# Interleaving GpSimd's row gathers with weight splits in a two-layer hybrid decoder step, and shifting some weight quarters to the mLSTM's load

**Profiler page.** One profiled execution on the slowest core, in us unless ns is written; L12 is line 12 of the kernel. 1 busy time (PEld: TensorE's weight loads), 2 busy tenths in 40 slices (PEclk: granted clock), 3 DMA queues, 4 the chain that ended last, 5 costly groups with the idle time before them and its releaser, 6 DMA issues.

```text
span 3268.5 us, 55571 instructions
## 1 busy us (share of the span) xinstructions
PE 2790.2 (85%) x21122; PEld 2659.2 (81%) x21122; DVE 1338.1 (41%) x2586; ACT 952.7 (29%) x1731; POOL 1084.3 (33%) x829
## 2 busy tenths in 40 slices
PE   3999978878978779999979997887889686998996
PEld 3989967877967769899978996777689575998996
DVE  4059445432333344343332791663032434441534
ACT  3222232222232243233332222221122222422331
POOL 2424322363321223144433342224433212332442
PEclk9999978889978879999989998887899777899998
DMA  3334521354441342333333344224536116232332
GB/s 140 111 93 116 163 60 55 107 169 149 119 142 49 86 135 69 101 94 92 92 104 111 96 115 145 64 64 135 154 125 200 49 50 168 61 97 88 88 92 88
DMA packets 179773, 346.26 MB, mean 106 GB/s; under 512 B 20928, under 2 KB 38096, under 8 KB 175104
## 3 DMA queue, kind: packets, MB, share of 16 engines
q1 hardware_dynamic: 155456, 285.44, 30.2%
q10 hardware_dynamic: 17856, 33.02, 2.9%
q0 software_dynamic: 6272, 25.17, 2.3%
HBM read 294.42 MB, written 49.14 MB: 105 GB/s over the span
## 4 chain that ended last, share of the span: by engine, by line
PE 73%; DVE 11%; DMA 4%; ACT 4%; issue 2%; SPq 2%; POOL 2%; DVEq 1%; ACTq 0%; POOLq 0%
PE gp L1017 58%; PE gp L1384 2%; DVE xl L1433 2%; DMA raw<-in_w_in 1%; PE pC L1306 1%; PE pC L1224 1%; PE pC L1328 1%; PE pC L1274 1%; POOL wl L646 1%; DVE on L1457 1%; POOL sl L655 1%; PE pD L1097 1%; PE pD L1099 1%; PE pA L1102 1%; DVE sl L2011 1%
## 5 line engine op out<-in xcount | busy, mean ns | idle before, releaser
L646 POOL TENSOR_TENSOR wl<-raw,wh 128x512 fp32r<-128x512 f32 x752 | 1015.4, 1355 | 2036.3 <-ACT wh L711 2017.9
L1017 PE MATMUL gp<-xh,wh 128*128 128x260 f32 x6016 | 1264.4, 292 | 120.0 <-POOL wl L646 63.1
L1017 PE MATMUL gp<-xl,wh 128*128 128x260 f32 x6016 | 1239.7, 288 | 0.0
L1017 PE MATMUL gp<-xh,wl 128*128 128x260 f32 x6016 | 1238.1, 288 | 0.0
L1017 PEld LDWEIGHTS gp<-xh,wh 128*128 128x128 f32 x6016 | 964.1, 196 | 134.3 <-issue 95.4
L1017 PEld LDWEIGHTS gp<-xl,wh 128*128 128x128 f32 x6016 | 958.4, 195 | 0.0
L1017 PEld LDWEIGHTS gp<-xh,wl 128*128 128x128 f32 x6016 | 955.6, 194 | 0.0
L711 ACT ACTIVATE wh<-raw 128x512 fp32r<-128x512 f32 x752 | 470.0, 631 | 1553.7 <-PE gp L1017 1453.1
L2040 DVE TENSOR_TENSOR ub<-ub,sl 128x520 f32<-128x520 f32 x32 | 32.4, 1014 | 223.8 <-ACT ub L993 223.8
L1818 DVE MAX8 sl<-sl 40x8 f32<-40x1025 f32 x64 | 78.1, 1221 | 22.5 <-DMA sl<-tmp_scores 11.4
L1820 DVE FIND_INDEX8 sl<-sl 40x8 uint32<-40x1025 f32 x64 | 77.5, 1211 | 0.0
(11 more groups left out here) (404 smaller groups left out, 2586.2 us busy)
## 6 DMA issues: line engine op xcount, KB each, us to landing
raw<-in_w_in SPq DMA_DIRECT2D x496, 256.0 KB, 3.1
raw<-in_w_out SPq DMA_DIRECT2D x128, 256.0 KB, 3.0
raw<-in_w_gate SPq DMA_DIRECT2D x128, 256.0 KB, 2.9
out_u<-ub ACTq DMA_DIRECT2D x124, 260.0 KB, 2.1
sl<-out_u SPq DMA_DIRECT2D x28, 1040.0 KB, 11.1
sl<-tmp_usr SPq DMA_DIRECT2D x24, 256.0 KB, 7.4
h<-in_x SPq DMA_DIRECT2D x4, 1040.0 KB, 8.3
tmp_mix<-sl SPq DMA_DIRECT2D x4, 1040.0 KB, 4.2
```

The costliest lines, as they stand in the source:

```text
L646: pool.tensor_tensor(wl[s][:, :, :], raw[s][:, :, :], wh[s][:, :, :].bitcast(F32), ALU.subtract)\
L1017: last = pe.matmul(gp[q][:, j, 0:HALF], w[s][:, k, :], x[:, k0 + k, j, :], start=(start and k == 0 and w is wh and x is xh), stop=(stop an ...
```

**Starting point.**

- median of 3 runs: 3266.6 us (3259.87 to 3281.06)
- profiled execution: 3270.31 us, span 3268.5 us
- TensorE busy: 2790.2 us (85%), mean granted clock 0.907
- GpSimd busy: 1084.3 us (33%)
- VectorE, ScalarE busy: 1338.1 us (41%), 952.7 us (29%)
- chain of waits, by engine: PE 73%, VectorE 11%, DMA 4%, ScalarE 4%, GpSimd 2%

**Reference program.**

```python
def mixer_layer(h, ...):
    c = split_cols(rmsnorm(h, g_norm) @ w_in)          # 2048 -> 7.9k columns
    a_o = attend(a_q, a_k, a_v, a_iq, a_ik, a_iw)      # sparse attention
    r_o, ret_s = retention(rope(r_q), rope(r_k), r_v, ret_s)
    m_o, m_c, m_n, m_m = mlstm(silu(conv(m_q, m_k)), m_v, i_pre, log_f, ...)
    g_o, gla_s = gla(g_q, g_k, g_v, log_a, gla_s)
    mixed = concat([a_o * silu(a_z), r_out * silu(r_z), m_out * silu(m_z), g_out * silu(g_z)])
    h = h + mixed @ w_out
    h = h + sigmoid(h @ ple_gw) * (pl @ ple_w)

def dsa_sample(q, k, v, qi, ki, wi, cache_k, cache_v, cache_kidx, page_table):
    idx = indexer_select(qi, wi, ki_all, qpos, 256)    # top 256 of 2049 per sample token
    ksel = cache_k[layer, page[idx // 128], idx % 128] # 256 rows of 512 floats per token
    vsel = cache_v[layer, page[idx // 128], idx % 128]
    return sparse_softmax(q, ksel, vsel, valid)
```

**Modification.** GpSimd's 16 key gathers and 16 value gathers each ran in one block, with the 12 splits of As.rows between the blocks. Now GpSimd goes through 4 gathers, then some splits (points As.r0 to As.r6 with 2, 2, 2, 1, 2, 3 and 3 quarters), and so on through both sets. Only GpSimd visits the new points; for the other engines As.rows is now the sum of 16 quarters (15 in the seven points, 1 in As.rows itself). As.pt goes from 10 quarters to 2, As.idx from 60 to 52, and M.kq from 4 to 11. Through the list's own bounds, M.tiles goes from 0 to 8 quarters and Ms.num, which ends where the input projection ends, from 8 to 5.

```diff
-... [("As.scores", 0), ("As.idx", 60), ("A.load", 4)]
+... [("As.scores", 0), ("As.idx", 52), ("A.load", 4)]
...
-PLAN += [("As.rows", 12), ("As.lt", 2), ("As.pt", 10), ("R.load", 12)]
+PLAN += [(f"As.r{_n}", _w) for _n, _w in enumerate((2, 2, 2, 1, 2, 3, 3))]
+PLAN += [("As.rows", 1), ("As.lt", 2), ("As.pt", 2), ("R.load", 12)]
...
-PLAN += [("Rs.state", 10), ("Rs.normed", 0), ("M.tiles", 0), ("M.load", 6), ("M.kq", 4)]
+PLAN += [("Rs.state", 10), ("Rs.normed", 0), ("M.tiles", 0), ("M.load", 6), ("M.kq", 11)]
...
                 for n in range(16):
                     gather(keys_gathered[n // 4], L, gathered(n), ins["cache_k"], ...)
-                cuts.upto("As.rows")
+                    if n % 4 == 3:
+                        cuts.upto(f"As.r{n // 4}")
                 for n in range(16):
                     if n % 4 == 0:
                         pool.wait_ge(dve_done, dve_at.at(L, f"As.k{n // 4}"))
                     gather(values_gathered[n // 4], L, gathered(n), ins["cache_v"], ...)
+                    if n % 4 == 3 and n < 15:
+                        cuts.upto(f"As.r{4 + n // 4}")
```

More of the change, by code:

```diff
@@ L81 @@
 FREE_TILES = ROWS["a_q"] // P
-PLAN = [("in", 4), ("As.load", 6)] + [(f"As.g{_g}", 1) for _g in range(1, 16, 2)] + [("As.scores", 0), ("As.idx", 60), ("A.load", 4)]
+PLAN = [("in", 4), ("As.load", 6)] + [(f"As.g{_g}", 1) for _g in range(1, 16, 2)] + [("As.scores", 0), ("As.idx", 52), ("A.load", 4)]
 for _c in range(T // C):
     PLAN += ([(f"A{_c}.chosen", 6 + 2 * _c)] if _c else []) + [(f"A{_c}.b", 2)]
-PLAN += [("As.rows", 12), ("As.lt", 2), ("As.pt", 10), ("R.load", 12)]
+PLAN += [(f"As.r{_n}", _w) for _n, _w in enumerate((2, 2, 2, 1, 2, 3, 3))]
+PLAN += [("As.rows", 1), ("As.lt", 2), ("As.pt", 2), ("R.load", 12)]
 for _c in range(T // C):
     PLAN += [(f"R{_c}.in", 2), (f"R{_c}.out", 2)]
-PLAN += [("Rs.state", 10), ("Rs.normed", 0), ("M.tiles", 0), ("M.load", 6), ("M.kq", 4)]
+PLAN += [("Rs.state", 10), ("Rs.normed", 0), ("M.tiles", 0), ("M.load", 6), ("M.kq", 11)]
 for _c in range(T // C):
```

**After the run.** Faster: a run takes 0.73% less time than it did.

The kernel takes 3245.81 us (median of 8 runs, 3237.75 to 3252.16) against 3268.48 us before, a ratio of 0.9927 with a 95% interval of 0.9909 to 0.9946: about 23 us less. The span of the profiled execution goes from 3268.5 to 3246.5 us. The granted clock is 0.909 after 0.907.

A forecast was written before the change was run, and what follows sets the result against it. TensorE was taken to bound the kernel, so only idle time filled or opened counts: minus 13, minus 12 and plus 9 make minus 16 us a layer, 32 in all, plus a few from the clock: 3230 us, range 3205 to 3262.

The forecast's parts named there:

- the mLSTM's load: TensorE's 23.3 us wait there: arriving quarters leave about 11 us, minus 12 us a layer, despite loads held back some 16 us.
- minus 13 us a layer: Sample attention: two or three gaps of 2 us each replace some 19 us of TensorE's waits for GpSimd's splits.
- the retention's load: Third wait, after the sample attention: some 5 us for weights loaded late, forecast to stay.
- Taking 8 quarters from the top-256 stage: Top-256 stage: safe, since VectorE waited 29.2 us for TensorE and 8 quarters are 25 us; nothing opens.
- The other quarters that were sent to that wait: mLSTM's load: M.kq's quarters beyond the 4 in hand still wait for the SiLU, ending 35 us after the last load began.
- Ms.num's loss: Ms.num loses 3 quarters where TensorE already stood 7.6 us for VectorE: plus 9 us a layer.
- gain from the clock: Whole kernel: fewer stops should keep TensorE's clock up somewhat, a few us more gained.

**Why the prediction was right in its direction and wrong at the mLSTM's load.**

The prediction gave 3230 us with a range of 3205 to 3262, and faster by over 1% as the likeliest class. The time, 3245.81 us, lies in the range; the gain is 0.73%, within 1%, and about 23 us where some 36 were forecast.

**The main cause of the gain is that GpSimd's gathers no longer block its weight splits.** TensorE stood 19.0 us a layer for splits between the key gathers and the products with the values; with the change it stands 4.9 us, in two gaps where two or three of 2 us were forecast. The waits before (640:735 us) and after (640:690):

```profile
PE gp L1017 <- POOL wl L646: 19.0, 2, 11.3
```

```profile
PE gp L1021 <- POOL wl L647: 4.9, 2, 2.5
```

The prediction gave minus 13 us a layer, and the waits fell by 14.1. With the alternation alone and every stage with the quarters that it had before, the kernel took 3247.88 us, 0.9927 of the kernel before, which is the whole gain of the change.

**Moving the quarters brought nothing on top.** It removes by itself one of the two waits that the alternation removes: moved alone, with the gathers in two blocks, the quarters gave a ratio of 0.9962. What else they did in the first layer cancels out. The waits at the mLSTM's load fell by 3.7 us, the wait for splits at the retention's load by 2.1 (5.5 to 3.4) and the waits for VectorE between the mLSTM's chunks by 2.3 (17.3 to 15.0), while those at Ms.num rose by 8.6.

**Taking 8 quarters from the top-256 stage was free, as forecast.** VectorE waited 29.2 us for TensorE there before and waits 6.2 us now.

**The step that failed is the mLSTM's load.** The prediction gave minus 12 us a layer; the waits fell from 23.3 to 19.6 us, minus 3.7. It had seen that 8 quarters go ahead of the loads and hold them back, and put that at 16 us, the time until the last tile is stored. The row of VectorE's last product of the retention, the first load of the mLSTM and the first chunk's transposes in the chain of waits before:

```profile
899.08 0.41 DVE on L1457
...
904.56 0.41 SPq L466
...
954.39 1.11 PE pA L1128 x4
```

From the end of the product to the start of the first load it is 5.1 us. After, the product ends at 850.17 us and the first load is issued at 877.21: 27.0 us. The last tile is not what held it: its store was issued at 869.67 us and landed 2.0 us later, which by itself would have been the 16 us of delay. SyncE was behind, since it issues everything in the order of its program. Ahead of the mLSTM's loads stand the weight loads that it runs 8 quarters ahead, and the last of them waits for a split that GpSimd makes after TensorE's last of the 8 quarters, which ends at 874.13 us; then comes a store of sample rows. The chain of waits after, and ScalarE's copy of these rows:

```profile
874.98 1.29 POOL wl L647
876.33 0.33 SPq L404
876.71 0.32 SPq L589
877.21 0.40 SPq L467
```

```profile
874.75 0.57 ACT L755 ACTIVATE tA<-pA 8x512 f32<-8x512 f32 x1
```

The rows were ready at 875.32 us and did not hold the store, but TensorE transposes them, too, only after all 8 quarters. So the loads come 22 us later, and the 8 quarters last 23.3 us: they fill only the time that they themselves open. With these 8 quarters put back in the top-256 stage, the waits were 20.1 us, only 0.5 us more, and the kernel took 3248.14 us, the same.

**The other quarters that were sent to that wait could not reach it.** TensorE had 10 quarters there before and has 10 now: 6 of M.load and the 4 that ScalarE cuts ahead. The 7 that follow are cut after the SiLU, as the prediction said, and run for 22.7 us behind it, where TensorE before the change had only 9.3 us to bridge, from the SiLU's end at 945.06 us to the first chunk's transposes at 954.39. With 3 of them moved to the part that ScalarE cuts before the SiLU, the wait fell from 16.6 to 11.6 us and the kernel took 3232.63 us.

**Ms.num's loss was sized right.** The prediction gave plus 9 us for 3 quarters fewer; its wait for VectorE rose from 7.6 to 14.3 us and the wait for splits ahead of it from 7.0 to 8.9, together plus 8.6. With M.kq at 8 in place of 11, so that the three quarters are back at Ms.num, the wait was 6.4 us and the kernel took 3229.66 us, a ratio of 0.9872. That this is the forecast time is chance: the forecast counted the loss.

**No gain from the clock is seen.** The prediction counted a few us for fewer stops. The granted clock went from 0.907 to 0.909, and TensorE's busy time for the same 21122 matmuls rose from 2790.2 to 2796.5 us. Over the seven profiled kernels, the two and their variants, it lies between 2788.3 and 2805.3 us, so a term of a few us cannot be told from the spread.

The forecast is less far off than its one wrong step makes it, and that is luck: the mLSTM's load gave 8.3 us a layer less than forecast, and part of that was made up by the 2.1 us at the retention's load, a wait that the prediction left as it was, and the 2.3 us between the chunks, which it did not count.

**What to carry to other kernels.**

Where an engine does two jobs in program order, and one of them feeds the bottleneck, cut the other into pieces no longer than the work that the bottleneck has in hand. Work that is moved into a wait fills it only if nothing that ends the wait stands behind it in any engine's program, and only if every engine that prepares it can do so before the wait ends; work placed beyond that merely runs later. Look also at where such work is taken from: three quarters taken from a stage that already waited cost 8.6 us there, and where they went they filled 0.8 us.

**What the runs showed of the hardware that was not expected.**

VectorE's product of gathered keys with the queries takes 1.2 us alone, and one took 5.32 us while GpSimd ran four splits back to back. The timelines of VectorE and of GpSimd, kernel before:

```profile
658.15 1.23 DVE L1958 TENSOR_TENSOR sl<-sl 128x1024 f32<-128x1024 f32 x1 [16.91 <-DMA tA<-tmp_usr]
...
660.94 5.32 DVE L1958 TENSOR_TENSOR sl<-sl 128x1024 f32<-128x1024 f32 x1
```

```profile
660.21 4.95 POOL L646 TENSOR_TENSOR wl<-raw,wh 128x512 fp32r<-128x512 f32 x4
```

The splits end at 665.16 us and the product 1.1 us later, about its own length: it seems to have waited for all four. The Trainium skill, page "SBUF — State Buffer", section "Who interferes with whom", says that a VectorE instruction with two inputs in SBUF contends with a GpSimd instruction that reads SBUF, and that the port pair that they share is an exclusive lock; the trace agrees, with 5.32 against 1.23 us. No cost of it shows in TensorE's waits of this stretch, none of which is for these products. The alternation changes which of VectorE's products meet splits: after, the first one took 4.18 us.
